# Samples' values: weights stationary, 16 columns, then turned by a product with the identity

### What is the reference?

```python
h = jnp.einsum('btd,de->bte', x, w_in)           # x: samples (128, 1, 1024)
gq, gk, gv, gr, ga, hq, hf, hi, hr, mg_a, mg_b = jnp.split(h, SPLIT_POINTS, axis=-1)
...
v = gv.astype(f32).reshape(B, T, GLA_HEADS, GLA_DV)       # branch A: 4 heads, values of 256
ih = hi.astype(f32).reshape(B, T, HGRN_HEADS, HGRN_DV)    # branch B: 8 heads, values of 128
...
S_new = jnp.exp(b_last[:, :, 0, :])[..., None] * S + jnp.einsum(
    'bhsk,bhsv->bhkv', kb * jnp.exp(b_last - b), vb)
```

### What does the change do?

The values, too, are projected with the weights stationary: two blocks of 128 value features with 8 products each of 16 columns, into the PSUM columns behind those of the other projections. VectorE rounds them to bf16 with one copy of 128 x 32 into a new tile `s_vb`. `pe_keys` turns them with two more products with the identity for each `x`, in the upper half of the keys' bank, and `dve_kt` copies 16 x 256 of them from there to `s_v`. `s_v` of `x` = 0 has one buffer in place of two, and the clearing of the second one in step 4 is gone.

```diff
+    s_vb = [sb.alloc(f"s_vb{x}", [128, 2, NS], BF16) for x in range(2)]
...
-    s_v = [[s_v[0], sb.alloc("s_v0o", [128, 256], BF16)], [s_v[1]]]
...
# pe_sample, x == 1 (x == 0 in the same way with WV)
-            cols = [(WGR, 256, 0), (WGR, 256, 128), None, (WGQK, 128, 0), (WGQK, 128, 1024)]
-            piece = WGV
+            cols = [(WGR, 256, 0), (WGR, 256, 128), None, (WGQK, 128, 0), (WGQK, 128, 1024),
+                    (WGV, 256, 0), (WGV, 256, 128)]
...
-        for c in range(8):
-            mm = e.matmul(bank[:, 256:512], lhsT=xT[:, c, 0:128], rhs=wslot(p, piece)[:, c * 256:(c + 1) * 256],
-                          start=(c == 0), stop=(c == 7))
...
# pe_keys
+        e.wait_ge(s_dve.s, s_dve.at("v", p, x))
+        for h in range(2):
+            e.matmul(bank[0:NS, 256 + h * 128:256 + (h + 1) * 128], lhsT=s_vb[x][:, h, :], rhs=ident_b[:], start=True,
+                     stop=True)
...
# dve_step
-        if i == 4:
-            e.wait_ge(fill_done.s, fill_done.at("ga", 3))
-            e.memset(s_v[0][1][:], 0.0).then_inc(s_dve.s, s_dve.up("svo"))
...
# dve_raw
-        e.tensor_copy(s_v[x][p % (2 - x)][0:NS, :], bank_of["smp", p, x][0:NS, 256:512]).then_inc(s_dve.s, s_dve.up("v", p, x))
+        e.tensor_copy(s_vb[x][:].rearrange("p j t -> p (j t)"), bank_of["smp", p, x][:, n:n + 2 * NS]).then_inc(
+            s_dve.s, s_dve.up("v", p, x))
...
# dve_kt
         if p > 0:
             e.wait_ge(km_pool.s, km_pool.at(4 * p - 1, x))
+            e.wait_ge(smp_done.s, smp_done.at("out", 4 * p - 1, x, 1))
+        else:
+            e.wait_ge(const_dve.s, const_dve.at("sv", x))
+        e.tensor_copy(s_v[x][0:NS, :], bank_of["kt", p, x][0:NS, 256:512]).then_inc(s_dve.s, s_dve.up("vt", p, x))
```

More of the change, by code:

```diff
@@ L146, in build_program @@
     assert sb.cur <= region
+    sb.cur = s_t_at
+    s_vb = [sb.alloc(f"s_vb{x}", [128, 2, NS], BF16) for x in range(2)]
+    assert sb.cur <= region
+    sb.cur = region
     th = [sb.alloc(f"th{h}", [128, 512], F32) for h in range(2)]
@@ L153, in build_program @@
     wlr = sb.alloc("wlr", [128, 512], BF16)
-    wga_at = sb.cur
     wga = sb.alloc("wga", [128, 240], BF16)
-    after_wga = sb.cur
-    sb.cur = wga_at
-    s_v = [[s_v[0], sb.alloc("s_v0o", [128, 256], BF16)], [s_v[1]]]
-    assert sb.cur == after_wga
     keT = [sb.alloc(f"keT{h}", [128, 512], BF16) for h in range(3)]
@@ L844, in pe_sample @@
         if x == 1:
-            cols = [(WGR, 256, 0), (WGR, 256, 128), None, (WGQK, 128, 0), (WGQK, 128, 1024)]
-            piece = WGV
-        else:
-            cols = [(WF, 256, 0), (WF, 256, 128), (WQ, 256, 0), (WQ, 256, 128), (WR, 256, 0), (WR, 256, 128)]
-            piece = WV
+            cols = [(WGR, 256, 0), (WGR, 256, 128), None, (WGQK, 128, 0), (WGQK, 128, 1024),
+                    (WGV, 256, 0), (WGV, 256, 128)]
+        else:
+            cols = [(WF, 256, 0), (WF, 256, 128), (WQ, 256, 0), (WQ, 256, 128), (WR, 256, 0), (WR, 256, 128),
+                    (WV, 256, 0), (WV, 256, 128)]
         for n, col in enumerate(cols):
@@ L859, in pe_sample @@
                 k0 = c * width + off
-                e.matmul(out, lhsT=wslot(p, w)[:, k0:k0 + 128], rhs=xT[:, c, 0:NS], start=(c == 0), stop=(c == 7))
-        for c in range(8):
-            mm = e.matmul(bank[:, 256:512], lhsT=xT[:, c, 0:128], rhs=wslot(p, piece)[:, c * 256:(c + 1) * 256],
-                          start=(c == 0), stop=(c == 7))
+                mm = e.matmul(out, lhsT=wslot(p, w)[:, k0:k0 + 128], rhs=xT[:, c, 0:NS], start=(c == 0),
+                              stop=(c == 7))
         mm.then_inc(smp_done.s, smp_done.up("p", p, x))
@@ L882, in pe_outer @@
                 if x == 1:
-                    mm = e.matmul(bank[:, j * 256:(j + 1) * 256], lhsT=kmask[1][:, n, :], rhs=s_v[1][0][:], start=True,
+                    mm = e.matmul(bank[:, j * 256:(j + 1) * 256], lhsT=kmask[1][:, n, :], rhs=s_v[1][:], start=True,
                                   stop=True)
@@ L888, in pe_outer @@
                         mm = e.matmul(bank[:, j * 256 + h * 128:j * 256 + (h + 1) * 128], lhsT=kmask[0][:, n, hs],
-                                      rhs=s_v[0][k // 4 % 2][:, hs], start=True, stop=True)
+                                      rhs=s_v[0][:, hs], start=True, stop=True)
             mm.then_inc(smp_done.s, smp_done.up("out", k, x, q))
@@ L1288, in dve_program @@
         for x in range(2):
-            e.memset(s_v[x][0][:], 0.0).then_inc(const_dve.s, const_dve.up("sv", x))
+            e.memset(s_v[x][:], 0.0).then_inc(const_dve.s, const_dve.up("sv", x))
             e.memset(kmask[x][:], 0.0).then_inc(const_dve.s, const_dve.up("km", x))
```

### What does the profiler show before the change?

One profiled execution on the slowest core, in us unless ns is written; L12 is line 12 of the kernel. 1 busy time (PEld: TensorE's weight loads), 2 busy tenths in 40 slices (PEclk: granted clock), 3 DMA queues, 4 the chain that ended last, 5 costly groups with the idle time before them and its releaser, 6 DMA issues.

```text
span 820.0 us, 18280 instructions; the slowest of 8 cores (815.6 to 820.0 us)
## 1 busy us (share of the span) xinstructions
PE 792.9 (97%) x5665; PEld 477.4 (58%) x5740; DVE 464.1 (57%) x919; ACT 428.5 (52%) x734; POOL 411.4 (50%) x428
## 2 busy tenths in 40 slices
PE   6999999999999999999999999989999999999995
PEld 2665656666656656656657656545555555555442
DVE  2447758758768758768667678632122122122777
ACT  2637747748657748557657567343211211211886
POOL 4237658556668565667564676561221221221465
PEclk9999999999999999999999999999999999999998
DMA  8987856473656463445731336853509311111494
GB/s 129 165 161 141 150 115 114 108 120 89 137 97 120 120 115 83 127 88 109 167 72 65 94 89 118 174 130 102 95 9 152 54 28 25 52 52 52 157 302 190
DMA packets 52348, 91.59 MB, mean 112 GB/s; under 512 B 29296, under 2 KB 34432, under 8 KB 51104
## 3 DMA queue, kind: packets, MB, share of 16 engines
q1 hardware_dynamic: 43952, 60.98, 27.8%
q0 software_dynamic: 8304, 29.44, 23.5%
HBM read 85.18 MB, written 26.28 MB: 136 GB/s over the span
## 4 chain that ended last, share of the span: by engine, by line
PE 84%; DMA 5%; issue 3%; DVE 3%; ACT 3%; POOL 1%; DVEq 0%; SPq 0%; ACTq 0%; POOLq 0%
PE PS L758 28%; PE PS L932 26%; PE PS L772 11%; PE PS L997 7%; DMA kd<-keT 2%; DMA xst<-xb 2%; PE PS L824 2%; PE PS L827 1%; PE PS L785 1%; DVE P L1389 1%; DMA S<-s 1%; PE PS L860 1%; PE PS L805 1%; PE PS L862 1%; PE PS L800 1%
## 5 line engine op out<-in xcount | busy, mean ns | idle before, releaser
L758 PE MATMUL PS<-xT,wu 128*128 128x512 bf16 x767 | 180.4, 379 | 2.8 <-ACT vbf L1133 1.1
L491 POOL TENSOR_TENSOR mT<-m,thb 128x413 bf16<-128x413 f32 (+1 forms) x40 | 42.2, 1056 | 163.0 <-DVE thb L1501 163.0
L758 PEld LDWEIGHTS PS<-xT,wu 128*128 128x128 bf16 x800 | 75.1, 98 | 77.2 <-issue 1.3
L932 PE MATMUL PS<-xT,wu 128*128 128x413 bf16 (+1 forms) x640 | 118.9, 338 | 0.6 <-DVE so L1465 0.6
L932 PE MATMUL PS<-onT,wu 128*128 128x413 bf16 (+1 forms) x640 | 118.8, 338 | 0.0
L1495 DVE SCALAR_TENSOR_TENSOR m<-tha,PS 128x413 f32<-128x413 bf16 (+1 forms) x40 | 23.4, 585 | 133.8 <-PE PS L932 128.8
L562 POOL CAST S0b<-S 128x1024 bf16<-128x1024 f32 x32 | 33.4, 1044 | 123.8 <-DVE S L1457 66.1
L1219 ACT ACTIVATE tha<-PS 128x413 bf16<-128x413 f32 (+1 forms) x40 | 20.7, 516 | 135.9 <-PE PS L932 135.9
L932 PEld LDWEIGHTS PS<-xT,wu 128*128 128x128 bf16 x640 | 62.2, 98 | 49.8 <-issue 0.8
L932 PEld LDWEIGHTS PS<-onT,wu 128*128 128x128 bf16 x640 | 62.2, 98 | 48.8
L552 POOL TENSOR_TENSOR onT<-G,rst 128x512 bf16<-128x512 f32 x64 | 80.6, 1288 | 0.0
(11 more groups left out here) (174 smaller groups left out, 1339.9 us busy)
## 6 DMA issues: line engine op xcount, KB each, us to landing
S<-s SPq DMA_DIRECT2D x32, 512.0 KB, 6.8
s<-S SPq DMA_DIRECT2D x32, 512.0 KB, 3.6
wu<-wp POOLq DMA_DIRECT2D x21, 512.0 KB, 9.5
wu<-fw POOLq DMA_DIRECT2D x8, 1024.0 KB, 10.2
xtp<-xtok SPq DMA_DIRECT2D x16, 512.0 KB, 6.1
y<-xn SPq DMA_DIRECT2D x16, 512.0 KB, 4.0
onT<-wp POOLq DMA_DIRECT2D x7, 512.0 KB, 12.0
xst<-xb POOLq DMA_DIRECT2D x4, 512.0 KB, 18.7
```

The source lines that it names most:

```text
L491: e.tensor_tensor(mT[:, dc, t0:t0 + n], m1[k % 2][:, 0:n], thb[k % 2][:, 0:n], op=ALU.add).then_inc(mt_pool.s, mt_pool.up(k))
L758: mm = e.matmul(bank[:], lhsT=wslot(st.p, piece)[:, col:col + 128], rhs=x[:, c, t0:t0 + BLK], start=(c == 0), stop=(c == 7))
L932: mm = e.matmul(bank[:, 0:n], lhsT=wu[:, 2 * (dc % 3) + q // 2, w0:w0 + 128], rhs=rhs, start=(c == 0), stop=(c == 7))
```

### How fast was the old version?

| | |
|---|---|
| time, median of 3 runs | 822.13 us (821.34 to 822.14) |
| the profiled execution: time, span of its slowest core | 821.84 us, 820.0 us |
| TensorE matmuls busy | 97% of the span |
| VectorE, ScalarE, GpSimd busy | 57%, 52%, 50% |
| share of TensorE in the chain that ended last | 84% |
| values' projection, line 862: 64 matmuls | 8.3 us busy |
| projections with 16 columns, line 860: 320 matmuls | 9.6 us busy |
| copy of 16 x 256 values, line 1421: 8 times | 402 ns each |

### Faster or slower?

The edit hardly moved the run time (-0.32%).

The changed kernel took 819.87 us, against 823.02 us for the kernel before (medians of 20 runs each). The ratio is 0.9968, with a 95% interval of 0.9960 to 0.9977: 2.6 us faster (1.9 to 3.3 us). In a second comparison the ratio was 0.9968 again (0.9955 to 0.9981). Some runs had one die or both at a lower clock and took longer; the ratios and core means leave these out, the medians do not. The time is that of the slowest of eight cores. Estimated from the spread of the runs, a difference of two core means can be off by 0.5 to 0.7 us within one comparison, and by 0.8 or 0.9 us where it is taken across two (95%).

A forecast was written before the change was run, and what follows sets the result against it. The prediction took TensorE to bound the kernel where the change acts: 7.0 us removed, 3.2 and 0.9 us added, 2.9 us less. With a little lost to waits, 2.7 us less gave 819.4 us, range 818.0 to 821.6 us.

The forecast's parts named there:

- TensorE bounds where the samples are projected: At the sample projections TensorE's matmuls are busy for 97% of the span; what leaves its stream leaves the time.
- The sum on TensorE: Values' projection, four passes and two branches: 7.0 us of wide products removed, 3.2 and 0.9 us added, 2.9 us less.
- A little goes into waits: Of the 2.9 us saved on TensorE, a little was expected to go into waits, leaving 2.7 us.
- Masked scores 0.2 to 0.3 us later: Two new VectorE copies, about 0.8 us, beside the keys' copies overrun 0.56 us idle; TensorE needs the scores later, nothing counted.
- The price of VectorE's new copies: Eight more VectorE copies of about 0.4 us each, beside the keys' copies; nothing counted for the delay to masked scores.
- the copies' new wait: The values' new wait is for outer products that TensorE did earlier in the same step; it costs nothing.
- The rival that the prediction had named: VectorE late in sample steps: saving becomes waits, copies cost 3.2 us, 825.3 us; slower by over 0.2% had chance 0.07.
- The time, 819.4 us predicted: Whole kernel: 2.7 us less, 819.4 us, range 818.0 to 821.6 us; faster by over 0.2% with chance 0.68.

### Why was the prediction right, with two steps off?

**TensorE bounds where the samples are projected, so its stream sets the time: right, and this is the main cause of the gain.** With the 64 old products of 256 columns put back beside the new ones, and VectorE's work as in the changed kernel, the kernel took 827.82 us and was 0.5% slower than the kernel before. The mean over the cores' spans was then 7.3 us above that of the changed kernel (give or take 0.9 us), where the products' rows sum to 7.0 us. The other way round, with 56 of the 64 products cut from the kernel before and nothing else changed, that mean fell by 6.2 us (give or take 0.5 us), and 56 x 109 ns is 6.1 us.

**The sum on TensorE, 7.0 us removed, 3.2 us (narrow products) and 0.9 us (products with the identity) added, 2.9 us less: right, within 0.2 us.** In the changed kernel 64 products of 16 columns took 1.60 us, 25 ns each, where 48 of them and eight of 256 columns had taken 2.07 us; the other branch saved 0.42 us. The seven products with the identity took 0.49 us where three had taken 0.27 us. Four passes make 2.7 to 2.8 us. The Trainium skill, page "TensorE: Matmul & The Clock Gate", section "Wait — 56ns, not 53.3ns?", states that products of few columns don't start closer than about 25 ns apart; the 25 ns here agree.

**A little goes into waits, 0.2 us: of the right size where it occurs, and smaller than what else moves.** The second of four passes has a new wait of TensorE for VectorE's copy of the keys, of 0.27 us on the slowest core; it came on one core in one profiled execution and on four in another. TensorE's waits for transfers moved by more: 4.1 us on average over the cores before, 5.4 and 6.2 us after. The stretch from the first sample products to the merge was 2.6 us shorter in one execution and 1.5 us in the other.

**Masked scores 0.2 to 0.3 us later, for which nothing was counted: off.** In the first pass, from which this was read, they were not late: the masking follows the start of the scores by 0.57 us where it had been 0.56 us. The two branches' new copies took 0.67 us more and not 0.8 us, and the prediction left out that TensorE's own four additional products with the identity put the scores 0.2 us later against the copies, so that 0.1 us of idle time was left. The lateness showed in the second pass instead, and from a cause that the prediction did not have. On the five cores that had the wait, in two executions, VectorE's second product for the prompt's keys, ahead of the copies, began about 0.5 us behind a product of GpSimd's and took 1.75 us; on the eleven other cores, and on all eight before, it began about 0.1 us ahead and took 0.68 us.

**The price of VectorE's new copies, counted as nothing: nearly right, but not nothing.** Doubled in three passes (2.3 us more work) they made the mean over the cores 0.9 us longer, barely beyond the noise of 0.8 us; cut to 8 columns there (1.5 us less work), 0.6 us shorter, which is within it. In the traces they cost 0.2 to 0.3 us, and only on cores where VectorE had been held as well: with the narrow copies two cores were held, and TensorE did not wait. The prediction had also said that the copies' new wait, for outer products that TensorE did earlier in the same step, costs nothing: in the second pass VectorE went from the products before the copies to the copies with no idle time. The rival that the prediction had named wanted the whole saving lost in waits for VectorE and the copies' 3.2 us paid on top, 825.3 us; neither came.

**The time, 819.4 us predicted: 819.87 us measured, a ratio of 0.9968 with an interval of 0.9960 to 0.9977.** 2.7 us of 822 us are 0.33%, the ratio says 0.32%. The mean over the cores fell by 3.2 us in one comparison, which agrees with the 2.7 to 2.8 us of TensorE's rows within its noise of 0.5 us. The prediction did not see that the merge, where nothing was changed, would be 1.2 to 1.3 us shorter in the profiles, of which 0.6 to 0.7 us is shorter waits at the last outer products for the samples, nor that waits for transfers would differ by 1.3 to 2.0 us. These two are of opposite sign, and that the total came out so near the sum is in part luck. No run took them apart, and neither is shown to come from the change: with most of the old products cut from the kernel before and nothing else touched, the merge was shorter by as much (240.2 us against 241.5 us) and the waits for transfers longer by as much (6.1 us against 4.1 us).

### What carries over to other kernels?

When few tokens go through a projection, let them be the moving operand: for 256 features that was 16 products at 25 ns, 0.40 us, against eight products of 256 columns at 109 ns, 0.87 us. Count from start to start in TensorE's timeline, since the lengths of pipelined products overlap, and add what turning the result back costs, here 0.22 us of the 0.89 us that the narrow products saved in a pass. And before taking small VectorE work away to see what it costs, narrow it too: taken out whole, it shifted VectorE against GpSimd here and brought a wait of its own.

### What did the runs show of the hardware?

That a kernel with six VectorE copies fewer was slower was not expected: the mean over the cores' spans was 3.7 us above that of the changed kernel. On all eight cores TensorE waited 1.8 us more for VectorE in one step. VectorE's two scalings of 128 x 16 elements there, which read two tiles in SBUF, started 0.02 us behind two GpSimd operations and took 2.91 us; where they started 0.34 us ahead of them, as in the changed kernel, they took 0.38 us. The same showed in a larger operation that no experiment aimed at, in the second pass: VectorE's product of 128 x 512 for the keys took 1.75 us on the eleven of 64 profiled cores where it began behind a GpSimd product, and 0.68 us on the 53 where it began about 0.1 us ahead. So where the two engines start such operations side by side, a shift of some tenths of a microsecond decides about 1.1 to 2.5 us of VectorE's time, as much as the whole change of this study won. Of the rest of the 3.7 us, 1.1 us was a longer wait for VectorE in the merge; what is left was not traced. What cost VectorE the start, 0.46 us in which it stood idle ahead of them, the trace does not show.
